# An encoder layer with a routed MoE: constants reordered, partial sums turned, out projection and router by token tile

**Trace summary.** How to read it: one execution, slowest core, us unless ns; L and a number is a source line. 1 busy time by engine, 2 the same in 40 slices (tenths; PEclk the granted TensorE clock), 3 DMA queues, 4 the chain that set the end, 5 groups by cost and what they waited for, 6 DMA issues and landing times.

```text
span 666.3 us, 6517 instructions
## 1 busy us (share of the span) xinstructions
PE 482.4 (72%) x2663; PEld 226.4 (34%) x2663; DVE 196.8 (30%) x341; ACT 63.0 (9%) x126; POOL 10.4 (2%) x55
## 2 busy tenths in 40 slices
PE   0879999999997994774684658667654964773574
PEld 0434588767554241231141114113211411231121
DVE  0133765647858432112010202011120202112002
ACT  2122010104032010010000001000000100011002
POOL 2120000000000000000000000000000000000000
PEclk9879999899999997898679779867978976698889
DMA  9999787766678899999999999999999999999994
GB/s 298 388 296 387 270 309 272 251 246 255 257 292 325 360 420 423 420 421 423 422 420 419 424 422 420 423 421 419 423 421 421 422 421 423 420 420 422 421 404 155
DMA packets 53839, 247.91 MB, mean 372 GB/s; under 512 B 5667, under 2 KB 5691, under 8 KB 29758
## 3 DMA queue, kind: packets, MB, share of 16 engines
q1 hardware_dynamic: 53822, 247.68, 92.8%
HBM read 246.63 MB, written 1.05 MB: 372 GB/s over the span
## 4 chain that ended last, share of the span: by engine, by line
DMA 44%; PE 43%; DVE 3%; issue 3%; SPq 3%; ACT 1%; POOL 1%; DVEq 0%; POOLq 0%; ACTq 0%
DMA ring<-in_expert_w_up 19%; DMA late_gate<-in_expert_w_down 14%; DMA arena<-in_expert_w_gate 10%; PE ps L571 8%; PE ps L759 7%; PE ps L559 7%; PE ps L786 5%; PE ps L669 4%; PE ps L746 3%; DMA arena<-in_expert_w_down 2%; PE ps L752 2%; SPq L438 1%; PE ps L526 1%; PE ps L541 1%; PE ps L550 1%
## 5 line engine op out<-in xcount | busy, mean ns | idle before, releaser
L759 PE MATMUL ps<-ring,arena 128*32 128x512 f32 x768 | 159.5, 800 | 107.0 <-issue 63.8
L759 PEld LDWEIGHTS ps<-ring,arena 128*32 128x32 f32 x768 | 41.4, 141 | 222.1 <-issue 220.3
L786 PE MATMUL ps<-late_gate,arena 128*32 128x512 f32 x480 | 67.8, 715 | 38.5 <-DMA late_gate<-in_expert_w_down 30.3
L759 PE MATMUL ps<-arena 128*32 128x512 f32 x256 | 73.3, 730 | 0.0
L571 PE MATMUL ps<-late_gate,ring 128*128 128x256 f32 x256 | 56.7, 380 | 0.0
L571 PEld LDWEIGHTS ps<-late_gate,ring 128*128 128x128 f32 x256 | 48.2, 190 | 7.6 <-issue 1.1
L559 PE MATMUL ps<-ring,late_gate 128*128 128x512 f32 x96 | 46.2, 641 | 2.6 <-ACT late_gate L930 2.6
L786 PEld LDWEIGHTS ps<-late_gate,arena 128*32 128x32 f32 x480 | 18.5, 128 | 82.8 <-issue 81.2
L1383 DVE TENSOR_SCALAR arena<-arena 128x512 f32<-128x512 f32 x8 | 3.4, 426 | 133.6 <-ACT arena L1001 133.6
L1396 DVE TENSOR_TENSOR arena<-ps,gate_ffn 128x1024 f32<-128x1024 f32 x7 | 8.6, 1225 | 104.9 <-PE ps L786 104.9
L1083 DVE SCALAR_TENSOR_TENSOR part<-ring,cvec,part 128x512 f32<-128x512 f32 x48 | 36.1, 752 | 1.7
(11 more groups left out here) (217 smaller groups left out, 335.4 us busy)
## 6 DMA issues: line engine op xcount, KB each, us to landing
ring<-in_expert_w_up SPq DMA_DIRECT2D x32, 2048.0 KB, 32.5
late_gate<-in_expert_w_down SPq DMA_DIRECT2D x30, 2048.0 KB, 14.3
ring<-in_expert_w_gate SPq DMA_DIRECT2D x16, 2048.0 KB, 17.9
arena<-in_expert_w_gate SPq DMA_DIRECT2D x16, 2048.0 KB, 22.3
ring<-in_ada_w SPq DMA_DIRECT2D x12, 2048.0 KB, 11.8
ring<-in_w_in SPq DMA_DIRECT2D x7, 2048.0 KB, 10.9
ring<-in_w_out SPq DMA_DIRECT2D x2, 2048.0 KB, 10.5
ring<-in_expert_w_down SPq DMA_DIRECT2D x4, 512.0 KB, 15.6
```

Source lines behind the costliest of these rows:

```text
L759: last = mm(dst[SLOTS * k:SLOTS * (k + 1), :], xgT[:, j, SLOTS * k:SLOTS * (k + 1)], w[2 * h + k // 2][:, k % 2, jj, :], start=(j == 0), s ...
L786: last = mm(ps_xy[SLOTS * k:SLOTS * (k + 1), n * 512:(n + 1) * 512], hidT[:, j, SLOTS * k:SLOTS * (k + 1)], w(k), start=(j == 0), stop=(j ...
```

**Timings so far.**

| what | value |
| --- | --- |
| time, median of 3 | 669.82 us (667.0 to 669.83) |
| the profiled execution's own time | 668.24 us |
| its span | 666.3 us |
| TensorE busy (PE) | 482.4 us, 72% |
| VectorE busy (DVE) | 196.8 us, 30% |
| ScalarE busy (ACT) | 63.0 us, 9% |
| GpSimd busy (POOL) | 10.4 us, 2% |
| HBM read | 246.63 MB, a mean of 372 GB/s over the span |
| largest shares of the chain that ended last | DMA 44%, PE 43% |

**Computes.**

```python
mod = jax.nn.silu(c) @ ada_w[l] + ada_b[l]
shift_m, scale_m, gate_m, shift_f, scale_f, gate_f = jnp.split(mod[:, None, :], 6, axis=-1)
h = rms_norm(x, norm_mix_g[l]) * (1.0 + scale_m) + shift_m
x = x + gate_m * mixer(h, positions, w_in[l], conv_w[l], conv_b[l], beta_ret[l], beta_conv[l], w_out[l])
h = rms_norm(x, norm_ffn_g[l]) * (1.0 + scale_f) + shift_f
x = x + gate_f * hier_moe(h, router_group_w[l], ..., expert_w_gate[l], expert_w_up[l], expert_w_down[l])
...
# mixer: proj = h @ w_in (seven sets of 512 columns); retention and a gated short conv on them;
#        return concatenate([y_ret, y_conv], axis=-1) @ w_out
# hier_moe, routing:
g_prob = softmax(t @ wg + bg)                        # 4 groups
g_top, g_idx = lax.top_k(g_prob, 1)
e_logits = (t @ we + be).reshape(n, 4, 8)            # 8 experts in each group
e_sel = take_along_axis(e_logits, g_idx[:, :, None], axis=1)[:, 0]
e_prob = softmax(e_sel)
e_top, e_idx = lax.top_k(e_prob, 2)
e_w = e_top / sum(e_top) * g_top
# then all 32 experts: out += (silu(t @ w_gate) * (t @ w_up) * weight) @ w_down, 1024 -> 512 -> 1024
```

**Patch.** GpSimd's constants: those that the front needs come first and raise `consts`; the rotary frequencies raise a semaphore of their own, and `before`, `slot_ids` and `rev` move behind the row broadcasts. `fold_pair` turns the partial sums with eight transposes, and VectorE reduces them. The out projection and its residual run by token tile; the router weights are scaled instead of the activations, and the logits are computed with tokens on partitions. Group and experts are chosen from the logits instead of from their exponentials, and the loads wait on correspondingly other counts.

```diff
@@ gpsimd
-            step(nc.gpsimd.memset(before[:, :], 1.0))
-            step(nc.gpsimd.affine_select(out=before[:, :], ...))
-            for i in range(HALF):
-                step(nc.gpsimd.memset(inv_freq[:, i:i + 1], f))
             step(nc.gpsimd.iota(dist, pattern=[[1, S]], ...))
-            step(nc.gpsimd.iota(slot_ids[:, :], ...))
-            step(nc.gpsimd.iota(rev[:, :], ...))
...
             pool.sem_inc(consts, 1)
+            for i in range(HALF):
+                step(nc.gpsimd.memset(inv_freq[:, i:i + 1], f))
+            pool.sem_inc(freq_ready, 1)
             for i, tile in enumerate((gate_mix, gate_ffn, final_g)):
...
+            step(nc.gpsimd.memset(before[:, :], 1.0))
+            step(nc.gpsimd.affine_select(out=before[:, :], ...))
+            step(nc.gpsimd.iota(slot_ids[:, :], ...))
+            step(nc.gpsimd.iota(rev[:, :], ...))
+            pool.sem_inc(consts, 1)
@@ sync
-                return wout_done, (u + 1) * TT
+                return wout_done, 3 + u
...
             sp.wait_ge(acc_open, 1)
+            sp.wait_ge(xn_ready, 2 * TT)
             sp.dma_start(slot2(down_slot[1]), down_part(first_two(1), 0)).then_inc(down_full[1], 16)
@@ tensor
             def fold_pair(u):
...
-                    last = mm(ps_fold[:, j:j + 1], both[:, j::KD], ones[:, 0:1], start=True, stop=True)
+                    last = nc.tensor.transpose(banks(0, 2)[:, j * P:(j + 1) * P], both[:, j::KD], ident[:, :])
...
-            pe.wait_ge(yret_ready, 2)
-            project_ret(0)
-            project_ret(1)
+            project_ret(0, 0)
+            project_ret(1, 0)
+            project_ret(0, 1)
             def turn_x1(t):
-                pe.wait_ge(x1_ready, TT + t + 1)
+                pe.wait_ge(x1_ready, 2 * t + 2)
...
+            def logits(t, blocks):
+                for j in blocks:
+                    pe.wait_ge(hT_act if j < KD // 2 else hT_dve, KD // 2 + t + 1)
+                    last = mm(banks(6 + t, 1)[:, 0:G + E], hT[:, j, t * P:(t + 1) * P], router_s[:, j, :],
+                              start=(j == 0), stop=(j == KD - 1))
...
             turn_x1(0)
-            pe.wait_ge(scales_ready, 2)
+            project_ret(1, 1)
             pe.wait_ge(router_in, 16 * 4)
...
-            turn_x1(1).then_inc(xT_done, 1)
+            pe.wait_ge(router_scaled, 1)
+            logits(0, range(KD // 2))
+            turn_x1(1)
+            logits(0, range(KD // 2, KD))
             pe.wait_ge(diag_ready, 1)
             mm(ps_q[...], ones[0:G + E, :], shift_diag[:, :], ...).then_inc(shift_spread, 1)
-            for j in range(KD):
-                wait_hT(1, j)
-                last = mm(ps_q[0:G + E, 0:S], router_w[:, j, :], hT[:, j, :], start=(j == 0), stop=(j == KD - 1))
-            pe.wait_ge(shift_ready, 1)
-            pe.wait_ge(logitsT_ready, 1)
-            for t in range(TT):
-                last = nc.tensor.transpose(ps_q[...], lgT[:, t * P:(t + 1) * P], ident[0:G + E, 0:G + E])
+            logits(1, range(KD))
             for t in range(TT):
-                if t:
-                    pe.wait_ge(expert_shift, 1)
                 for n in range(2):
...
@@ scalar
-            for n in range(2):
-                for t in range(TT):
-                    act.wait_ge(x1_ready, TT * n + t + 1)
-                    half_norm(1, t, n)
+            def hT_half(t):
+                act.wait_ge(xT_done, t + 2)
+                nc.scalar.copy(hT[:, 0:KD // 2, t * P:(t + 1) * P],
+                               banks(2 * t, 1).rearrange("p (j s) -> p j s", j=KD // 2)).then_inc(hT_act, 1)
...
-            hT_by_act(1, banks(0, 4))
-            nc.scalar.copy(lgT[:, :], ps_q[0:G + E, 0:S]).then_inc(logitsT_ready, 1)
+            hT_half(1)
@@ vector
             def fold_pair_out(u):
...
-                tt(modcol[...], ps_fold[:, 0:KD], mod_bias[:, u // 2, :], ALU.add).then_inc(fold_read, 2)
+                step(v.tensor_reduce(dst, banks(0, 2).rearrange("p (j q) -> p j q", j=KD), AX.X, ALU.add))
+                tt(dst, dst, mod_bias[:, u // 2, :], ALU.add).then_inc(fold_read, 2)
...
-            fold_pair_out(8)
...
+            fold_pair_out(8)
             scales(1, 10)
+            tt(router_s, router_w[:, :, :], scale_a[:, 1, :].unsqueeze(2).broadcast_to([P, KD, G + E]),
+               ALU.mult).then_inc(router_scaled, 1)
             ada_sums(10)
+            ada_sums(11, range(3))
...
-            for n, src in ((0, ps_s), (1, ps_q)):
-                for t in range(TT):
-                    dve.wait_ge(wout_done, n * TT + t + 1)
+            for t in range(TT):
+                for n, src in ((0, ps_s), (1, ps_q)):
+                    dve.wait_ge(wout_done, 2 * t + n + 1)
                     residual(t, n, src[:, t * U:(t + 1) * U], gate_mix)
+                    if (t, n) == (0, 1):
+                        ada_sums(11, range(3, 6))
+                    if (t, n) == (1, 0):
+                        hT_half(0)
+                        ada_sums(11, range(6, KD))
...
-            hT_by_dve(1, banks(0, 4))
+            hT_half(1)
             norm_rows(1, 0, TT + 1)
             norm_rows(1, 1, TT + 2)
-            v.tensor_copy(shift_rows[:, :], ps_q[:, U:U + G + E]).then_inc(shift_ready, 1)
-            ada_sums(11, range(3))
...
-            first_max(gp, G, col(1), rt[:, 2, :, 0:G], group_hot)
+            below_top(glg, G, rt[:, 0, :, 0:G], rt[:, 2, :, 0:G], group_hot, col(0))
...
-            first_max(rt[:, 5, :, :], EG, col(3), rt[:, 7, :, :], rt[:, 8, :, :])
-            first_max(rt[:, 9, :, :], EG, col(4), rt[:, 7, :, :], rt[:, 10, :, :])
+            below_top(rt[:, 6, :, :], EG, rt[:, 4, :, :], rt[:, 7, :, :], rt[:, 8, :, :], col(0))
+            below_top(rt[:, 9, :, :], EG, rt[:, 5, :, :], rt[:, 7, :, :], rt[:, 10, :, :], col(3))
...
             v.tensor_copy(more_i[0:1, 0:1], cnt[0:1, 1:2]).then_inc(more_ready, 1)
-            ada_sums(11, range(3, KD))
             gathered_hi(1)
```

More of the change, by code:

```diff
@@ L163, in hybrid_retention_moe_layer @@
         weighted = [x_flat[:, h * (S + P):(h + 1) * (S + P)] for h in range(5)] + [scored[:, h] for h in range(3)]
+        router_s = scored.rearrange("p a c -> p (a c)")[:, 0:KD * (G + E)].rearrange("p (j c) -> p j c", j=KD)
         cvec = sb("cvec", [P, 4, KD])
@@ L166, in hybrid_retention_moe_layer @@
         c_wide = c_wide_flat[:, :].rearrange("p (j c) -> p j c", j=KD)
-        lgT = sb("lgT", [G + E, S])
         lg_sb = sb("lg_sb", [P, TT, G + E])
@@ L241, in hybrid_retention_moe_layer @@
         h_read = sem("h_read")
-        logitsT_done = sem("logitsT_done")
-        logitsT_ready = sem("logitsT_ready")
+        router_scaled = sem("router_scaled")
         last_step = sem("last_step")
@@ L246, in hybrid_retention_moe_layer @@
         consts = sem("consts")
+        freq_ready = sem("freq_ready")
         act_step = sem("act_step")
@@ L303, in hybrid_retention_moe_layer @@
         shift_spread = sem("shift_spread")
-        shift_ready = sem("shift_ready")
         group_shift = sem("group_shift")
         group_exp = sem("group_exp")
-        expert_shift = sem("expert_shift")
+        second_found = sem("second_found")
         expert_exp = sem("expert_exp")
@@ L470, in _ @@
                                     pattern=[[-1, P]], channel_multiplier=1))
-            step(nc.gpsimd.memset(before[:, :], 1.0))
-            step(nc.gpsimd.affine_select(out=before[:, :], in_=before[:, :], compare_op=ALU.is_gt, fill=0.0, base=0,
-                                    pattern=[[1, P]], channel_multiplier=-1))
-            for i in range(HALF):
-                f = float(np.float32(ROPE_BASE ** (-2.0 * i / DH)))
-                step(nc.gpsimd.memset(inv_freq[:, i:i + 1], f))
             step(nc.gpsimd.iota(dist, pattern=[[1, S]], base=0, channel_multiplier=-1,
[L478 to L481, removed]
                            allow_small_or_imprecise_dtypes=True))
@@ L490, in _ @@
             pool.sem_inc(consts, 1)
+            for i in range(HALF):
+                f = float(np.float32(ROPE_BASE ** (-2.0 * i / DH)))
+                step(nc.gpsimd.memset(inv_freq[:, i:i + 1], f))
+            pool.sem_inc(freq_ready, 1)
             for i, tile in enumerate((gate_mix, gate_ffn, final_g)):
@@ L495, in _ @@
                 nc.gpsimd.partition_broadcast(tile[:, :], wide_rows[:, i * D:(i + 1) * D], P).then_inc(wide_ready, 1)
+            step(nc.gpsimd.memset(before[:, :], 1.0))
+            step(nc.gpsimd.affine_select(out=before[:, :], in_=before[:, :], compare_op=ALU.is_gt, fill=0.0, base=0,
+                                    pattern=[[1, P]], channel_multiplier=-1))
+            step(nc.gpsimd.iota(slot_ids[:, :], pattern=[[1, (MAX_PASS + 1) * SLOTS]], base=1, channel_multiplier=0,
+                           allow_small_or_imprecise_dtypes=True))
+            step(nc.gpsimd.iota(rev[:, :], pattern=[[-1, EG]], base=EG, channel_multiplier=0,
+                           allow_small_or_imprecise_dtypes=True))
```

(158 more changed lines are left out.)

4 lines of the change are left out of this document (removed).

**Predicted.** Memory bounds the kernel from about 221 us; ahead of it, TensorE and the router chain set the time. Terms 6.2 + 5 - 1 + 2.7 + 1.2, about 14 us, less 1 to 2, gave 657 us, range 653 to 663.5.

**Effect.** Faster: a run takes 2.8% less time than it did.

The kernel after took 650.69 us (median of 4, 649.0 to 652.17) against 669.83 us (667.0 to 670.58) for the kernel before on the same chip: a ratio of 0.9724, 95% interval 0.9692 to 0.9755. The profiled execution has a span of 647.3 us where it was 666.3.

What follows compares the result with a forecast made beforehand.

Steps and rivals of the forecast that it cites:

- the deduction: In the shorter front before the expert weights stream, some loads land late: 1 to 2 us taken off the gain.
- The constants: GpSimd's start: with frequency memsets, `before`, `slot_ids` and `rev` moved, the constants the chain needs come about 6.2 us earlier.
- The two folded pairs: On TensorE: each pair costs 3.59 us, eight transposes 1.04 us; 2.5 us saved, twice, 5 us.
- The reduction that the turned pairs add on VectorE: On VectorE, added for the folded pairs: claimed to fall where that engine has slack; no cost put on it.
- Out projection and router by token: Projection's end to logits 9.7 us, estimated 7; from there to the mask 5.5 us, estimated 4.3: gains 2.7 and 1.2 us.
- the turned tile: In the out projection, turning the first residual tile ahead of the last product gives 1.0 us back.
- The other side that the forecast named: In the front, late weight units and VectorE as limit make TensorE wait and loads go out late: near 674 us; slower, 0.03.

**Why the forecast had the way right and the size wrong.**

The forecast was 657 us, with 653 as its lower end; the kernel took 650.69. The main cause of the measured 19.1 us is the one it named: the kernel is a chain up to the first refill of the expert weights, and bound by memory from there on (DMA share 1.00, 414 GB/s, from 202.43 to 640 us). In the traces of seven kernels, whose refills lie between 202.43 and 220.99 us, the span ends 444.8 to 445.5 us behind the refill. What the front gained came off the end one for one.

At the refill the gain was 18.56 us; the forecast had summed about 14 and taken 1 to 2 off. Ahead of the query projection 7.9 us were gained where 6.2 had been put, by the folded pairs and what follows them 6.8 for 5, by the out projection and router 3.8 for 2.9 (with 0.1 us in between), and late loads, for which the 1 to 2 us were taken off, cost nothing. All four steps, three terms and the deduction, erred to the same side, each by about 1 to 2 us, and no single one makes up the miss. Some 1 us of the 19.1 may be no gain at all: the kernel before took 669.83 us in the 4 executions of this comparison, and 668.57 us in 25 others, which spread from 664.85 to 673.12.

- The constants were put at 6.2 us, by counting the frequency memsets and the small fills off the chain. With that part alone the kernel took 662.54 us, 6.0 less than before, and the refill came 5.7 us earlier. The size holds for that part, but the picture behind it was incomplete. GpSimd stood idle for 9.16 us ahead of its first affine select, and the forecast left that time where it was. It vanished with the change and the constants came 15 us earlier, not 6. That hardly mattered, because the first modulation weights landed only at about 13 us and were the next limit. Either way alone is enough: with only an unread iota added behind the broadcasts, and nothing moved, the idle time vanished and the kernel took 662.56 us; with the constants moved and the idle time still there (9.61 us), the first products started at 13.91 us, and it took 664.36 us.
- The two folded pairs were put at 5 us, by their own durations, 3.59 us against an estimated 1.04. They were 0.89 us each, 5.4 in all. **This term was too small.** Its estimate for a turned pair was 0.15 us too long, and it left out what the pairs do to what follows. In the kernel before, the granted clock was 0.67 in the 5.24 us behind the first pair, and the next group of 16 large products took 8.76 us; with turned pairs the clock was 1.00, and the group took 7.06. With the turned pairs alone the kernel took 660.92 us, 7.65 less than before, and the stretch from the first pair to the refill was 6.78 us shorter.
- The reduction that the turned pairs add on VectorE was said to fall into slack. It did: with the turned pairs alone TensorE was busy for 143.29 of 143.29 us from the query projection to the end of the out projection.
- Out projection and router by token were put at 2.7 + 1.2 us less 1.0 for the turned tile, 2.9 in all. In the trace the way to the logits was 3.2 us shorter (9.7 to 6.5), the choice of the experts 1.0 (5.5 to 4.5), and the turned tile cost 0.9: 3.3 us. Against a kernel with only the constants and the pairs changed the refill came 3.8 us earlier, measured from the first pair; about 0.5 of that is that kernel's own, as its stretch from the projection to the refill took 25.2 us with a granted clock of 0.93, and 24.7 us with 1.00 in the kernel before. The estimate was near, and slightly low.
- One to 2 us were taken off, because loads would land late in a shorter front. **This step was wrong.** From the query projection to the end of the out projection TensorE was busy throughout (143.4 of 143.4 us), and its only wait for a weight unit in the front was the one for the first. The loads followed, and from the projection's end to the refill the DMA share rose from 0.79 to 1.01.
- The remaining 2 us or so lie ahead of the query projection, which started 7.86 us earlier after the change, and 5.69 us earlier with the constants alone. The first products account for 6.04 of the 7.86 (19.07 to 13.03 us). The stretch from them to the projection shrank from 27.3 to 25.5 us; 1.0 of that is one VectorE instruction (1.15 us before, 0.18 after) that no longer runs under a row broadcast, for which the forecast had no term. The rest differs between executions and goes roughly with the granted clock of the stretch: with reordered constants it took 26.9 us at 0.70, 26.0 at 0.84 and 25.5 at 0.82 in three kernels that do the same up to there, and with the constants in the old order 27.3 at 0.83 before and 23.5 at 0.98 with the turned pairs alone, which do not touch it. What fixes the clock there was not tested; as three kernels with the same front differ by 1.4 us, part of the gain there is luck.

The other side that the forecast named, weight units too late and VectorE as the limit, near 674 us, did not happen in any run.

**What to carry to other kernels.**

Find the instant from which a kernel is bound by memory to its end, and count everything ahead of it by when that instant comes. If the stretch behind it has the same length in each variant, single parts can be priced by this mark and added, and a deduction for late loads needs a row that shows one. Price a group of products not only by its own duration, but also by the granted clock of what follows (here 0.67 behind a pair of 3.59 us, and 1.00 behind one of 0.89); and look for idle time marked "issue" near an engine's start, since it can, as here (9.16 us against 0.49), go with the instruction with which the program ends.

**What the runs showed of the hardware.**

**Idle time of GpSimd moved with the instruction that its part ends with.** Ahead of the first affine select GpSimd was idle for 9.16, 9.65 and 9.61 us in the three kernels that end with the broadcasts or an affine select, and for 0.5 us in the four that end with an iota. In those the idle time stood between 45 and 58 us, ahead of the first iota behind the broadcasts, and was 11.45 to 11.93 us, in time that nobody waited for. What GpSimd does in it, no trace shows; in the kernel before, the DMA queues for instructions moved nothing from 3 to 12 us. The idle time was shorter at the start than in mid-run, both while weights were being loaded (DMA share 0.98 to 1.00 and 1.04 to 1.05); whether the loads make a difference was not tested.

**Behind products of one column the clock fell.** A folded pair of products with one column each keeps TensorE busy for 3.59 us by the profile, with weight loads through 3.58 of them, and the granted clock was still 1.00 during it. In the 5.2 us behind the first such pair it was 0.67 or 0.68 in all four kernels that have it. That is an average: in the kernel before it was 1.00 from 125.26 to 126.1 us, 0.50 from 126.5 to 129.4, and 1.00 from 129.8 on. Behind the second it fell in one of them (0.68) and stayed at 1.00 in three, so the pair is not all that decides. Behind the six turned pairs of the three other kernels it stayed at 1.00.

**Instructions of VectorE took up to 1.34 us under a row broadcast, and 0.20 outside.** Timeline of VectorE in the kernel after, with GpSimd's broadcasts running at 40.99, 42.52 and 43.98 us for 1.3 us each:

```profile
40.21 0.20 DVE L1127 TENSOR_SCALAR arena<-arena 128x64 f32<-128x64 f32 x1
...
41.22 1.18 DVE L1131 TENSOR_SCALAR arena<-arena 128x64 f32<-128x64 f32 x1
...
42.66 1.21 DVE L1125 TENSOR_SCALAR arena<-arena 128x64 f32<-128x64 f32 x1
...
44.13 1.34 DVE L1127 TENSOR_SCALAR arena<-arena 128x64 f32<-128x64 f32 x1
```

The same line 1127 takes 0.20 us alone and 1.34 us under a broadcast. Which instructions take longer, no run here shows, as in the kernel with only the turned pairs two of them (at 41.48 and 41.69 us) took their usual 0.17 us inside the recorded span of a broadcast (40.66 to 41.96 us). In the kernel before, one such instruction stood on the chain just ahead of the query projection; with an earlier start it is done before the broadcasts begin, and takes 0.18 us. The chain of the kernel before:

```profile
44.01 1.15 DVE scale_a L1089
...
46.41 16.25 PE ps L559 x32
```
